# A decoder step in f32: unused matmuls ahead of TensorE's first two transposed tiles, and one eviction of the up-projection moved ahead of a weight's low part

## The chip, the core and the metric

The kernel runs on one core of a Trainium2 chip. The metric is the device time of one execution in microseconds (us), given as the median of three runs. A core has TensorE (PE in the rows; its weight loads, which overlap matmuls, are PEld), VectorE (DVE), ScalarE (ACT), GpSimd (POOL) and SyncE (SP), which run their own instruction streams and meet at semaphores. TensorE alone writes the eight banks of PSUM; VectorE and ScalarE read them.

## What is computed

One layer of a hybrid decoder for 1024 prompt tokens and 32 sample tokens (8 sequences of 4), all of it in float32. Cut to what matters here:

```python
h = rmsnorm(x, g_mix_pre)
z = h @ w_in                      # pool | (q,k,v) x 3 groups | gates
pool_out = pool_mixer(z[..., :POOL_WIDTH], ...)
attn = dilated attention of three head groups, combined by their softmax denominators
merged = sigmoid(gate_pool) * (pool_out @ w_branch_pool) + sigmoid(gate_attn) * (attn @ w_branch_attn)
x = x + rmsnorm(merged @ w_out, g_mix_post)
up = rmsnorm(x, g_ffn_pre) @ ffn_w_up          # (1056, 1024) @ (1024, 5632)
c = ffn_conv_b + causal depthwise conv of width 3 over up
act = gelu(c[..., :D_FF]) * c[..., D_FF:]
x = x + rmsnorm(act @ ffn_w_down, g_ffn_post)
```

Outputs are both groups' rows and the updated states (pool rows, keys, values, the last two rows of up).

## The kernel before

**Number format.** A float32 product is made of three matmuls on rounded operands: each operand is split into a high part (`..._hi`, made by ScalarE's copy into the fp32r type) and a low part (`..._lo`, VectorE's subtraction of the high part from the original), and hi·hi, hi·lo and lo·hi are summed in PSUM. A few places, the attention's products among them, use plain f32 operands.

**The start.** SyncE loads the token tiles (`xr`, 128 x 1024) and the quarters of `w_in` (`qw_stage`). For each tile ScalarE squares and sums (L1600, L1602), VectorE makes the reciprocal and the normed tile `hn` (L2051, L2057), TensorE transposes it in eight 128 x 128 pieces (`turn_tile`, L1124), ScalarE copies the high part out of PSUM (`hT_hi`, L1582) and VectorE makes the low part (`hT_lo`, L2065). `v_slot(0, n)` (L1152) then makes the values of tile n in 24 matmuls of 256 columns; it needs tile n's low part and, for n = 0, the eight split quarters of the weight (ScalarE L1612, VectorE L2082). TensorE's own list is: tile 0, tile 1, then for n = 0 to 8 `v_slot(0, n)` and the transposes of tile n + 2. GpSimd's list begins with a memset of `eps` (L921), whose semaphore `pool_set` ScalarE waits for. ScalarE's and VectorE's lists are written by hand too and fixed: on ScalarE, `square(2)` and the copy of tile 1 stand behind the eighth weight quarter.

**Up.** The 1024 x 5632 product `up` goes over FC = 22 column blocks f, each a pair of 128 channels (the two halves that the gate multiplies). A block is one step of Winograd's form of Strassen's 2 x 2 scheme: seven products of half the rows and half the depth, in TensorE's order 1, 2, 6, 7, 4, 5, 3, each of 24 matmuls of 264 columns (4 depth steps x 3 part pairs x 2 column halves, L1448). A product may begin only when the bank it writes has been evicted, and when its weight's low part is there. The evictions are VectorE's `c11`, `with_p6`, `with_p7`, `c21`, `c22`, `c12`; `c21` (L2566) adds product 4 to a sum in SBUF and thereby frees banks 0 and 1, which product 3 writes next; `c12` (L2571 to L2573) frees them again after product 3, for product 2 of the next block. TensorE's order around them:

```python
product(4, q + 4, slot[4], 0).then_inc(p_done, 1)
turn_tails(f - 1)
pe.wait_ge(c_out, f * 7 + (U0 + 2))
product(5, q + 5, slot[5], 4).then_inc(p_done, 1)
pe.wait_ge(c_out, f * 7 + (U0 + 4))          # c21
product(3, q + 6, slot[6], 0).then_inc(p_done, 1)
```

The next block's weights are prepared meanwhile. `low_weights(f * 7 + 7, ...)` and `low_weights(f * 7 + 8, ...)` (L2486) are VectorE's low parts for products 1 and 2 of block f + 1; they wait for ScalarE's high parts (L1874), which stand on ScalarE behind `tails_out` (L1963), and that waits for TensorE's `turn_tails` (L1431). GpSimd forms the sums of weight quarters that the scheme needs (`ws_sum`, L1038 to L1046). VectorE does the convolution's two later taps (`near` L2601, `far` L2606) behind ScalarE's first tap (L1945), the gated product (L2616) and, in every second block (even f from 2 to 20, where `pair[1]` is 1), four row sums of the activations (L2625, L2626, L2628, and L2632 near the end). VectorE's list for a block is the function `up(f, r, ...)` under `@block.vector`. The loop over f = 1 to 20 runs four blocks a turn; f = 0 and f = 21 stand apart.

**Down** follows: seven products of the same scheme over 22 depth steps (L1517), bound by TensorE.

Of the kernel before, what the change touches and what calls it, by code (L numbers as in the profile page):

```python
# [23 lines left out]
P = 128  # L24
# [73 lines left out]
def build(nc, io):  # L98
    ctx = ExitStack()
    with ctx:  # L100
        def sem(name):
            return ctx.enter_context(nc.semaphore(name))
# [107 lines left out]
        qkT = [sb(f"qkT{s}", [P, 4, P]) for s in range(3)]  # L210
# [148 lines left out]
        PS = ctx.enter_context(nc.psum_tensor("PS", [P, 8, 512], F32))  # L359
# [76 lines left out]
        pool_set = sem("pool_set")  # L436
# [481 lines left out]

        @block.gpsimd
        def _(pool):  # L920
            pool.memset(eps[:, :], EPS).then_inc(pool_set, 1)  # L921
            pool.wait_ge(gain_in, 16)
            for dst, src in ((mask[:, :], io["c_mask"].rearrange("p b k -> p (b k)")), (smask[:, :], io["c_smask"]), (count[:, :, :], io["c_count"]),
# [187 lines left out]
        def _(pe):  # L1111
# [8 lines left out]
            def turn_tile(u, tiles, n, s, bank):  # L1120
                pe.wait_ge(hn_ready[u], n + 1)
                pe.wait_ge(ht_done[u], n + 1)
                for c in range(KC):
                    last = pe.transpose(PS[:, bank + c // 4, (c % 4) * P:(c % 4 + 1) * P],  # L1124
                                        tiles[s][:, c * P:(c + 1) * P], ident[:, :])
                last.then_inc(ht_turned[u], 1)
# [48 lines left out]
            def turn_unit(g, u):  # L1175

                n = g * NU + u
                pe.wait_ge(rope_done, g * NTILE + u + 2)
                need(pe, a_qkT, n)
                bank = 6 if g == 2 else 2  # L1180
                if (g, u) == (2, 0):
                    pe.wait_ge(a_pT_hi, 2 * NU)
                for c in range(4):
                    last = pe.transpose(PS[:, bank, c * P:(c + 1) * P], zr[(u + 1) % 3][:, c * P:(c + 1) * P], ident[:, :])  # L1184
                last.then_inc(a_turned, 1)
# [47 lines left out]
            def beat(g, j):  # L1233
# [6 lines left out]
                if 0 <= j - 2 < NU:  # L1240
                    turn_unit(g, j - 2)

            pe.wait_ge(ident_in, 16)
            turn_tile(0, hn, 0, 0, 2)
            turn_tile(0, hn, 1, 1, 4)
            for n in range(NTILE):
                v_slot(0, n)
# [789 lines left out]
        def _(dve):  # L2037
# [446 lines left out]
            def low_weights(q, slot, src):  # L2484
                dve.wait_ge(w_hi, q + (U0 + 1))
                dve.tensor_tensor(wr_lo[slot][:, :, :], src, wr_hi[slot][:, :, :].bitcast(F32), ALU.subtract).then_inc(w_lo, 1)  # L2486

            def quarter(f, r, a, h, place):
                low_weights(f * 7 + place, (7 * r + place) % 4, tw_stage[a][:, h * HK:(h + 1) * HK, :])

            def summed(f, r, n, place):
                low_weights(f * 7 + place, (7 * r + place) % 4, ws_sum[n - 1][:, :, :])
# [8 lines left out]
            def low_t(count, n, b):  # L2501
                dve.wait_ge(t_hi_done, U0 + count)
                dve.tensor_tensor(t_lo[n][:, :, b * BH:(b + 1) * BH], t_sum[n][:, :, b * BH:(b + 1) * BH],  # L2503
                                  t_hi[n][:, :, b * BH:(b + 1) * BH].bitcast(F32), ALU.subtract).then_inc(t_lo_done, 1)
# [43 lines left out]
            def c11(f):  # L2548
                dve.wait_ge(p_done, f * 7 + (U0 + 2))
                dve.wait_ge(u_out, f + (U0 + 1))  # L2550
                dve.tensor_tensor(cext[0][:, 2:2 + HALF].rearrange("p (b t) -> p b t", b=2), PS[:, 0:2, 0:BH], p1[:, :, :],
                                  ALU.add).then_inc(c_out, 1)

            def with_p6(f):
                dve.wait_ge(p_done, f * 7 + (U0 + 3))
                dve.tensor_tensor(u2[:, :, :], PS[:, 4:6, 0:BH], p1[:, :, :], ALU.add).then_inc(c_out, 1)

            def with_p7(f):
                dve.wait_ge(p_done, f * 7 + (U0 + 4))
                dve.wait_ge(c_out, f * 7 + (U0 + 2))  # L2560
                dve.tensor_tensor(u3[:, :, :], PS[:, 2:4, 0:BH], u2[:, :, :], ALU.add).then_inc(c_out, 1)

            def c21(f):
                dve.wait_ge(p_done, f * 7 + (U0 + 5))
                dve.wait_ge(c_out, f * 7 + (U0 + 3))
                dve.tensor_tensor(cext[1][:, 2:2 + HALF].rearrange("p (b t) -> p b t", b=2), PS[:, 0:2, 0:BH], u3[:, :, :],  # L2566
                                  ALU.add).then_inc(c_out, 1)
# [19 lines left out]
            def c12(f):  # L2587
                dve.wait_ge(p_done, f * 7 + (U0 + 7))
                dve.wait_ge(c_out, f * 7 + (U0 + 5))
                right_half(0, 0, 1, u2).then_inc(c_out, 1)  # L2590

            def edges(f):
                dve.wait_ge(chist_t, f + 1)
                for x in range(2):
                    edge = dve.tensor_copy(samples(cext[x][:, 2 + TP:CW_], 6)[:, :, 0:2],
                                           PS[:, 6, x * P:x * P + 2 * NB].rearrange("p (b t) -> p b t", t=2))
                edge.then_inc(cedge, 1)

            def near(f, a):
                dve.wait_ge(conv0[a], f + 1)  # L2600
                dve.scalar_tensor_tensor(cacc[a][:, 2:CW_], cext[a][:, 1:CW_ - 1], taps[1][:, bass.ds(f + a * FC, 1)],  # L2601
                                         cacc[a][:, 2:CW_], ALU.mult, ALU.add).then_inc(conv_step, 1)

            def far(f, a):
                dve.wait_ge(conv_step, f * 2 + (2 - a))
                dve.scalar_tensor_tensor(cacc[a][:, 2:CW_], cext[a][:, 0:CW_ - 2], taps[0][:, bass.ds(f + a * FC, 1)],  # L2606
                                         cacc[a][:, 2:CW_], ALU.mult, ALU.add).then_inc(conv_done[a], 1)
# [12 lines left out]
            def row_sums(i):  # L2620

                a11, a21, a22 = cact[0][:, 0:DQ], cact[0][:, DQ:TP], cact[1][:, DQ:TP]
                dve.wait_ge(act_ready, i * 2 + 2)
                dve.wait_ge(row_out, i * 16 + ROW_OUT)
                dve.tensor_tensor(row_sum[:, 0, :], a21, a22, ALU.add).then_inc(row_step, 1)  # L2625
                dve.tensor_tensor(row_sum[:, 2, :], a11, a21, ALU.subtract).then_inc(row_step, 1)  # L2626
                dve.wait_ge(row_step, i * 4 + (ROW_STEP + 1))
                dve.tensor_tensor(row_sum[:, 1, :], row_sum[:, 0, :], a11, ALU.subtract).then_inc(row_step, 1)  # L2628
# [5 lines left out]
            def up(f, r, first=False, last=False, pair=None):  # L2634

                if not first:
                    near(f - 1, 1)
                    c12(f - 1)
                    summed(f, r, 3, 3)
                    far(f - 1, 1)  # L2640
                if first:
                    dve.wait_ge(t_sums, TS0 + 5)
                    low_t(5, 2, 1)
                    low_t(6, 3, 1)
                    c11(f)
                    quarter(0, 0, 1, 1, 4)
                    low_t(4, 4, 0)
                    low_t(7, 4, 1)
                    with_p6(f)
                    low_t(8, 1, 1)  # L2650
                    summed(f, r, 4, 6)
                    low_weights(7, 3, tw_stage[0][:, 0:HK, :])
                    edges(f)
                else:
                    quarter(f, r, 1, 1, 4)
                    near(f - 1, 0)
                    far(f - 1, 0)
                    summed(f, r, 1, 5)
                    dve.wait_ge(conv_done[0], f)
                    c11(f)  # L2660
                    dve.wait_ge(conv_done[1], f)
                    edges(f)
                    with_p6(f)
                    summed(f, r, 4, 6)
                    gated_up(*pair)
                with_p7(f)
                if pair and pair[1]:
                    row_sums(pair[0])
                if not last and not first:
                    low_weights(f * 7 + 7, (7 * r + 7) % 4, tw_stage[0][:, 0:HK, :])  # L2670
                c21(f)
                if not last:
                    low_weights(f * 7 + 8, (7 * r + 8) % 4, tw_stage[0][:, HK:KC, :])
                else:
                    low_down(0)
                c22(f, first)
                if not last:
                    low_weights(f * 7 + 9, (7 * r + 9) % 4, ws_sum[1][:, :, :])
                if pair and pair[1]:
                    last_row_sum(pair[0])  # L2680
# [112 lines left out]
            for s in range(5, NDOWN):  # L2793
# [4 lines left out]
                n, m = divmod(s, FM)  # L2798
# [41 lines left out]
```

## Time and profile before

| | |
|---|---|
| median of 3 runs | 1479.74 us (1479.66 to 1479.76) |
| profiled execution | 1480.35 us, of it 1478.3 us from its first to its last instruction (the span) |
| TensorE matmul busy | 1446.8 us, 98% of the span |
| VectorE busy | 1003.6 us, 68% |
| ScalarE, GpSimd busy | 584.9 us, 475.8 us |
| chain that ended last | PE 89%, DVE 5%, ACT 2%, issue 2%, DMA 1% |
| chain, largest lines | L1448 28%, L1276 17%, L1517 13% |

The profile is of one execution. A busy time is the sum of an engine's instruction times; an idle stretch of TensorE is given with what ended it. The stretch of up goes from 760 to 1240 us after the start of the span.

### The profile page before, as it was taken

The numbers are of one execution on the slowest core, as the hardware profiler recorded it, in microseconds if no ns is written. First come the engines' busy times: TensorE is split into PE (matmuls) and PEld (weight loads), VectorE is DVE, ScalarE is ACT, GpSimd is POOL, SyncE is SP. The second block draws the span as 40 slices with busy tenths as digits, with TensorE's granted clock in tenths as the row PEclk, the third lists the DMA queues.
The fourth block names the chain that finished last, engine by engine and source line by source line (L and its number), as shares of the span: only waits on it lengthen the run. The fifth ranks groups of instructions, "written<-read, shape, count | busy, mean of one in ns | idle before, by whom it ended". The sixth has DMA issues, their size and how long they took to land.

```text
span 1478.3 us, 25391 instructions
## 1 busy us (share of the span) xinstructions
PE 1446.8 (98%) x9396; PEld 1337.7 (90%) x9396; DVE 1003.6 (68%) x1587; ACT 584.9 (40%) x1067; POOL 475.8 (32%) x405
## 2 busy tenths in 40 slices
PE   7999999999999999999999999999999999999998
PEld 6889999999999999988879999999999998777786
DVE  6566474566687652256678888888888888556587
ACT  7234133233333341134454344344434435334353
POOL 1123225241386647304423424433442441000000
PEclk9999999999999999999999999999999999999999
DMA  8234456452243447725426667666763326875562
GB/s 273 63 96 146 130 158 197 145 184 72 86 149 118 136 155 274 267 79 176 176 83 222 224 211 243 217 219 212 264 228 121 109 67 212 305 265 173 166 220 101
DMA packets 159880, 256.58 MB, mean 174 GB/s; under 512 B 18115, under 2 KB 112065, under 8 KB 157487
## 3 DMA queue, kind: packets, MB, share of 16 engines
q1 hardware_dynamic: 146023, 209.74, 44.5%
q0 software_dynamic: 13488, 45.15, 7.8%
q8 instruction: 53, 0.87, 0.2%
q10 hardware_dynamic: 288, 0.59, 0.1%
q14 instruction: 28, 0.23, 0.0%
HBM read 202.23 MB, written 97.41 MB: 203 GB/s over the span
## 4 chain that ended last, share of the span: by engine, by line
PE 89%; DVE 5%; ACT 2%; issue 2%; DMA 1%; POOL 0%; SPq 0%; DVEq 0%; ACTq 0%; POOLq 0%
PE PS L1448 28%; PE PS L1276 17%; PE PS L1517 13%; PE PS L1171 9%; PE PS L1404 6%; PE PS L1152 5%; PE PS L1228 2%; PE PS L1200 1%; PE PS L1525 1%; PE PS L1214 1%; PE PS L1376 1%; PE PS L1133 1%; PE PS L1184 1%; PE PS L1124 1%; DVE h_lo L2503 0%
## 5 line engine op out<-in xcount | busy, mean ns | idle before, releaser
L1448 PE MATMUL PS<-h_lo,wr_hi 128*128 128x264 f32 x1056 | 216.0, 284 | 0.0
L1448 PEld LDWEIGHTS PS<-h_lo,wr_hi 128*128 128x128 f32 x1056 | 164.3, 188 | 0.0
L1448 PE MATMUL PS<-h_hi,wr_hi 128*128 128x264 f32 x704 | 147.3, 290 | 7.8 <-DVE cext L2566 6.7
L1448 PE MATMUL PS<-t_hi,wr_hi 128*128 128x264 f32 x704 | 149.4, 290 | 2.7 <-issue 2.7
L1448 PE MATMUL PS<-t_hi,wr_lo 128*128 128x264 f32 x704 | 145.4, 284 | 0.0
L2540 DVE TENSOR_TENSOR down_lo<-down_stage,down_hi 128x1024 fp32r<-128x1024 f32 x77 | 92.6, 1223 | 63.4 <-ACT down_hi L1930 62.9
L1930 ACT ACTIVATE down_hi<-down_stage 128x1024 fp32r<-128x1024 f32 x77 | 81.1, 1059 | 111.9 <-PE PS L1525 72.4
L1448 PEld LDWEIGHTS PS<-h_hi,wr_hi 128*128 128x128 f32 x704 | 109.0, 189 | 13.8 <-DVE wr_lo L2486 7.7
L1517 PE MATMUL PS<-down_hi 128*128 128x512 f32 x308 | 120.7, 392 | 0.1
L1517 PE MATMUL PS<-down_lo,down_hi 128*128 128x512 f32 x308 | 120.6, 391 | 0.0
L1517 PE MATMUL PS<-down_hi,down_lo 128*128 128x512 f32 x308 | 120.4, 391 | 0.0
L1448 PEld LDWEIGHTS PS<-t_hi,wr_hi 128*128 128x128 f32 x704 | 109.9, 189 | 3.6 <-issue 3.1
L1448 PEld LDWEIGHTS PS<-t_hi,wr_lo 128*128 128x128 f32 x704 | 109.9, 188 | 0.0
L2204 DVE TENSOR_TENSOR tw_lo<-tw_stage,tw_hi 128x1024 fp32r<-128x1024 f32 (+1 forms) x28 | 53.8, 1923 | 80.0 <-ACT tw_hi L1685 79.9
L1448 PE MATMUL PS<-h_hi,wr_lo 128*128 128x264 f32 x528 | 107.6, 285 | 0.0
L2486 DVE TENSOR_TENSOR wr_lo<-tw_stage,wr_hi 128x512 fp32r<-128x512 f32 x66 | 64.9, 984 | 59.6 <-ACT wr_hi L1874 59.6
L1276 PE MATMUL PS<-hT_hi,tw_hi 128*128 128x352 f32 x480 | 104.6, 326 | 0.0
L1276 PE MATMUL PS<-hT_hi,tw_lo 128*128 128x352 f32 x480 | 103.5, 323 | 0.0
L1276 PE MATMUL PS<-hT_lo,tw_hi 128*128 128x352 f32 x480 | 103.3, 323 | 0.0
L1088 POOL DMA_DIRECT2D acts<-cact x22 | 12.2, 557 | 278.5 <-DVE cact L2617 264.8
L1945 ACT ACTIVATE cacc<-cext,cols 128x1072 f32<-128x1072 f32 x44 | 56.6, 1287 | 74.0 <-DVE cext L2573 71.7
L1276 PEld LDWEIGHTS PS<-hT_hi,tw_hi 128*128 128x128 f32 x480 | 81.4, 189 | 1.3
(350 smaller groups left out, 3673.0 us busy)
## 6 DMA issues: line engine op xcount, KB each, us to landing
tw_stage<-in_ffn_w_up SPq DMA_DIRECT2D x88, 256.0 KB, 4.7
out_k_s<-in_cache_k_w SPq DMA_DIRECT2D x8, 2044.0 KB
out_v_s<-in_cache_v_w SPq DMA_DIRECT2D x8, 2044.0 KB
qb<-zs SPq DMA_DIRECT2D x24, 512.0 KB, 5.3
acts<-cact POOLq DMA_DIRECT2D x22, 528.0 KB, 10.1
w_pair<-in_ffn_w_down SPq DMA_DIRECT2D x22, 512.0 KB, 4.7
wsum<-w_pair POOLq DMA_DIRECT2D x22, 512.0 KB, 5.1
asum<-row_sum POOLq DMA_DIRECT2D x11, 1024.0 KB, 6.0
```

Source lines behind the costliest of these rows:

```text
L1152: last = pe.matmul(PS[:, bank, 0:GW], tokens(x, 0, n, k), w[:, k, :], start=(k == 0 and i == 0), stop=(k == KC - 1 and i == 2))
L1171: last = pe.matmul(PS[:, bank, :], tokens(x, g, j - 1, k), w[:, k, :], start=(k == 0 and i == 0), stop=(k == KC - 1 and i == 2))
L1228: last = pe.matmul(PS[:, 7, h * DH:(h + 1) * DH], PTm[:, h, blk * P:(blk + 1) * P], vr[(n - 1 + blk) % 10][:, h * DH:(h + 1) * DH], start= ...
L1276: last = pe.matmul(PS[:, bank + b, 0:BW], w[s][:, k, :], x[:, k, b * BW:(b + 1) * BW], start=(k == 0 and j == 0), stop=(k == kc - 1 and j ...
L1404: last = pe.matmul(PS[0:rows, 2 * (i % 2) + b, :], x, w[:, k, b * 512:(b + 1) * 512], start=(k == 0 and j == 0), stop=(k == KC - 1 and j = ...
L1448: last = pe.matmul(PS[:, bank + b, 0:BH], w[slot][:, k, :], x[:, k, b * BH:(b + 1) * BH], start=(k == 0 and j == 0), stop=(k == HK - 1 and ...
L1517: mm = pe.matmul(PS[:, bank_of(n, t), :], x[:, 0, rows], w[:, 1, :], start=(m == 0 and j == 0), stop=(m == FM - 1 and j == 2))
L1930: act.activation(d_hi[s % NWD], d_stage[s % NWD], ACT.Copy).then_inc(wd_hi_done, 1)
L1945: act.activation(cacc[a][:, 2:CW_], cext[a][:, 2:CW_], ACT.Identity, scale=taps[2][:, bass.ds(f + a * FC, 1)], bias=cb[:, bass.ds(f + a * ...
L2204: dve.tensor_tensor(tw_lo[s][:, 0:kc, :], tw_stage[s][:, 0:kc, :], tw_hi[s][:, 0:kc, :].bitcast(F32), ALU.subtract).then_inc(tw_lo_done, 1)
L2486: dve.tensor_tensor(wr_lo[slot][:, :, :], src, wr_hi[slot][:, :, :].bitcast(F32), ALU.subtract).then_inc(w_lo, 1)
L2540: dve.tensor_tensor(d_lo[s % NWD], d_stage[s % NWD], d_hi[s % NWD].bitcast(F32), ALU.subtract).then_inc(wd_lo_done, 1)
```

## The change

It has two parts. At the start, GpSimd first fills `qkT[0]` (128 x 512, f32; a buffer of the attention, not used until later) with ones, and TensorE multiplies two 128 x 128 pieces of it 36 times ahead of the first tile's transposes and 24 times between those and the second tile's. The products go to bank 7 and nothing reads them. In up, for f = 1 to 20, `c21` goes ahead of `low_weights(f * 7 + 7, ...)`; f = 0 and f = 21 keep their order.

```diff
         @block.gpsimd
         def _(pool):
+            pool.memset(qkT[0][:, :, :], 1.0)
             pool.memset(eps[:, :], EPS).then_inc(pool_set, 1)
...
+            def idle_products(n):
+                for i in range(n):
+                    pe.matmul(PS[:, 7, 0:P], qkT[0][:, 0, :], qkT[0][:, 1, :], start=True, stop=True)
+
+            pe.wait_ge(pool_set, 1)
+            idle_products(36)
             pe.wait_ge(ident_in, 16)
             turn_tile(0, hn, 0, 0, 2)
+            idle_products(24)
             turn_tile(0, hn, 1, 1, 4)
...
                 with_p7(f)
                 if pair and pair[1]:
                     row_sums(pair[0])
+                c21(f)
                 if not last and not first:
                     low_weights(f * 7 + 7, (7 * r + 7) % 4, tw_stage[0][:, 0:HK, :])
-                c21(f)
                 if not last:
```

VectorE's instructions in an even block of the loop, from the third row sum to `c22` (`cext` is the convolution's input, `u` the sums in SBUF, `wr_lo` and `wr_hi` the weight's parts; by this stage `a_turned` counts finished products, `a_out` evictions and `a_qkT` high parts). Before:

```order
L2628 TENSOR_TENSOR row_sum<-row_sum,cact_213 128x512 [waits ident_in]
L2485 REGISTER_ALU
L2486 TENSOR_TENSOR wr_lo_233<-tw_stage_67,wr_hi_229 128x512 [waits a_qkT]
L2566 TENSOR_TENSOR cext_211<-PS,u_218 128x528 [waits a_out,a_turned]
L2485 REGISTER_ALU
L2486 TENSOR_TENSOR wr_lo_234<-tw_stage_67,wr_hi_230 128x512 [waits a_qkT]
L2583 TENSOR_TENSOR u_225<-PS,u_225 128x528 [waits a_turned]
```

And of the change:

```order
L2636 TENSOR_TENSOR row_sum<-row_sum,cact_213 128x512 [waits ident_in]
L2574 TENSOR_TENSOR cext_211<-PS,u_218 128x528 [waits a_out,a_turned]
L2493 REGISTER_ALU
L2494 TENSOR_TENSOR wr_lo_233<-tw_stage_67,wr_hi_229 128x512 [waits a_qkT]
L2493 REGISTER_ALU
L2494 TENSOR_TENSOR wr_lo_234<-tw_stage_67,wr_hi_230 128x512 [waits a_qkT]
L2591 TENSOR_TENSOR u_225<-PS,u_225 128x528 [waits a_turned]
```

The eviction now stands directly behind the row sum, and the two low parts follow one another with no eviction between them.

TensorE's first instructions (`hn_99` and `hn_100` are the two buffers of the normed tile). Before:

```order
L1124 MATMUL PS<-ident,hn_99 128x128 [waits ht_done0,hn_ready0,ident_in]
L1124 MATMUL PS<-ident,hn_99 128x128 x7
L1124 MATMUL PS<-ident,hn_100 128x128 [waits ht_done0,hn_ready0]
L1124 MATMUL PS<-ident,hn_100 128x128 x7
L1152 MATMUL PS<-wv_hi,hT_hi 128x256 [waits qw_lo,ht_done0]
```

And of the change:

```order
L1246 MATMUL PS<-qkT_128 128x128 [waits pool_set]
L1246 MATMUL PS<-qkT_128 128x128 x35
L1125 MATMUL PS<-ident,hn_99 128x128 [waits ht_done0,hn_ready0,ident_in]
L1125 MATMUL PS<-ident,hn_99 128x128 x7
L1246 MATMUL PS<-qkT_128 128x128 x24
L1125 MATMUL PS<-ident,hn_100 128x128 [waits ht_done0,hn_ready0]
L1125 MATMUL PS<-ident,hn_100 128x128 x7
L1153 MATMUL PS<-wv_hi,hT_hi 128x256 [waits qw_lo,ht_done0]
```

Both transposed tiles now have products ahead of them in TensorE's list, and those wait only for `pool_set`.

## Rows read from the trace of the kernel before

**Rows 1.** TensorE's waits: line, releaser, us in total, times, longest

```profile
PE PS L1448 <- DVE cext L2566: 6.7, 11, 1.0
...
PE PS L1404 <- DVE wo_lo L2389: 1.0, 1, 1.0
```

**Rows 2.** Timeline of TensorE: start us, us, line, count [idle before <-releaser]

```profile
8.60 1.94 PE L1124 MATMUL PS<-ident,hn 128*128 128x128 f32 x8 [8.60 <-DVE hn L2057]
12.65 1.97 PE L1124 MATMUL PS<-ident,hn 128*128 128x128 f32 x8 [2.12 <-DVE hn L2057]
...
15.70 0.34 PE L1152 MATMUL PS<-wv_hi,hT_hi 128*128 128x256 f32 x1
...
18.11 1.10 PE L1124 MATMUL PS<-ident,hn 128*128 128x128 f32 x8
19.24 0.38 PE L1152 MATMUL PS<-wv_hi,hT_hi 128*128 128x256 f32 x1
...
22.20 1.03 PE L1124 MATMUL PS<-ident,hn 128*128 128x128 f32 x8
```

**Rows 3.** Timelines of ScalarE and VectorE, 10 to 18 us

```profile
10.99 1.01 ACT L1582 ACTIVATE hT_hi<-PS 128x1024 fp32r<-128x1024 f32 x1
13.62 1.54 ACT L1612 ACTIVATE wv_hi<-qw_stage 128x256 fp32r<-128x256 f32 x4 [1.62 <-DMA qw_stage<-in_w_in]
...
16.77 1.28 DVE L2057 SCALAR_TENSOR_TENSOR hn<-xr,rstd,gb 128x1024 f32<-128x1024 f32 x1
```

**Rows 4.** Timeline of VectorE in one even block, f = 2

```profile
822.70 0.69 DVE L2628 TENSOR_TENSOR row_sum<-row_sum,cact 128x512 f32<-128x512 f32 x1
824.75 1.71 DVE L2486 TENSOR_TENSOR wr_lo<-tw_stage,wr_hi 128x512 fp32r<-128x512 f32 x1 [1.36 <-ACT wr_hi L1874]
826.38 0.70 DVE L2566 TENSOR_TENSOR cext<-PS,u 128x528 f32<-128x528 f32 x1
827.00 1.14 DVE L2486 TENSOR_TENSOR wr_lo<-tw_stage,wr_hi 128x512 fp32r<-128x512 f32 x1
828.06 0.69 DVE L2583 TENSOR_TENSOR u<-PS,u 128x528 f32<-128x528 f32 x1
...
831.16 1.34 DVE L2601 SCALAR_TENSOR_TENSOR cacc<-cext,cols,cacc 128x1072 f32<-128x1072 f32 x1 [0.46 <-ACT cacc L1945]
```

**Rows 5.** Timeline of TensorE around products 3 (f = 2) and 2 (f = 3)

```profile
826.22 0.40 PE L1448 MATMUL PS<-t_hi,wr_lo 128*128 128x264 f32 x2
827.21 0.51 PE L1448 MATMUL PS<-h_hi,wr_hi 128*128 128x264 f32 x2 [0.58 <-DVE cext L2566]
...
833.37 0.51 PE L1448 MATMUL PS<-h_hi,wr_hi 128*128 128x264 f32 x2
```

**Rows 6.** Timeline of GpSimd in the block f = 2

```profile
822.25 2.29 POOL L1038 TENSOR_TENSOR ws_sum<-tw_stage 128x512 f32<-128x512 f32 x1
824.62 1.29 POOL L1041 TENSOR_TENSOR ws_sum<-ws_sum,tw_stage 128x512 f32<-128x512 f32 x1
825.87 1.72 POOL L1042 TENSOR_TENSOR ws_sum<-tw_stage,tw_stage 128x512 f32<-128x512 f32 x1
```

**Rows 7.** Timeline of GpSimd, the memset of `eps`

```profile
0.88 0.10 POOL L921 MEMSET eps<- 128x1 f32 x1 [0.29 <-POOLq L2832]
```

**Rows 8.** GpSimd by line: count | busy us, mean ns | idle before

```profile
L1080 POOL MEMSET chist<- 128x256 f32 x1 | 0.3, 312 | 5.3 <-PE PS L1404 5.3
```

**Rows 9.** TensorE by line and shape: count | busy us, mean ns | idle before

```profile
L1228 PE MATMUL PS<-vr,PTm 128*128 128x64 f32 x280 | 33.9, 270 | 0.0
L1214 PE MATMUL PS<-ident,Pm 128*128 128x128 f32 x140 | 20.4, 281 | 0.3 <-ACT Pm L1636 0.3
```

**Rows 10.** Timeline of TensorE in the attention, plain f32 products

```profile
218.04 1.90 PE L1228 MATMUL PS<-vr,PTm 128*128 128x64 f32 x16
```

**Rows 11.** Chain that ended last, in order of time: start us, us, what

```profile
802.65 14.76 PE PS L1448 x120
...
839.68 5.85 PE PS L1448 x48
```

## The prediction

> **What bounds the kernel now.** TensorE: the page has it busy for 98% of the span, and the chain that ended last runs through it for 89%. So I read its waits first. At the start it waits 8.6 us for the first normed tile and 2.1 us for the second [rows 2]. In up it waits 6.7 us, in 11 places, for one VectorE line, the eviction `c21`; the other lines' waits come to 1 us or less but for one of the entry into up, which the change leaves alone [rows 1]. What the change can touch is thus known: the slow clock at the start, and those 11 waits.
>
> *The start.* From 12.65 us to 15.70 TensorE began eight transposes and six matmuls of 256 columns, one every 0.22 us (the eight alone took 1.97); from 19.24 to 22.20 it began 24 such matmuls, one every 0.12 [rows 2]. That is TensorE at 1.2 GHz and then at 2.4; before it rose at 15.70 it had worked without a gap for 3.05 us. (The clock column shows 1.00 here too; the spacing of the matmuls is the better witness.) But look at what it meets next: at 18.11 us it transposes the third tile, whose `hn` ran from 16.77 to 18.05 us on VectorE [rows 3]. That hangs on ScalarE, which stood still for 1.62 us until a weight landed at 13.62 us [rows 3] and then worked through its list. None of it waits for TensorE. A faster second tile reaches the same wall at 18.05.
>
> *Up.* In every second block (even f, 10 times from f = 2 to 20; the eleventh wait is at f = 0, which keeps its order) VectorE's row sums end at 823.39, it idles, makes product 1's low part from 824.75 for 1.71 us, then `c21` at 826.38; product 3 begins at 827.21, where its turn was at 826.22 + 0.24 = 826.46 [rows 4, 5]. In odd blocks, without row sums, `c21` is in time.
>
> The low part itself needs some 0.6 us. It took 1.71 as GpSimd's sum L1041 ran until 825.9; the next low part ended at 828.14, 0.55 after GpSimd's L1042 at 827.6 [rows 4, 6]. VectorE's operations with two operands in SBUF and GpSimd's sums exclude each other; `c21`, with one operand in PSUM, took its 0.70 us beside L1042.
>
> **Part 1, the unused products.** GpSimd's memset of 128x512 comes ahead of `eps`, whose memset was at 0.88 us [rows 7]. A memset of 128x256 took 0.31 us [rows 8]; twice the size takes 0.5 to 0.6 by that. ScalarE, which waits for `eps`, loads a table before it needs it, so the later `eps` costs nothing; TensorE begins at about 1.55 us.
>
> What does one product cost? `weigh_values` (L1228) and `turn_probs` (L1214) go over the same heads and blocks with one call each, yet the trace has 280 matmuls of the one and 140 of the other [rows 9]: a plain f32 product is carried out as two matmuls, a transpose as one. 16 of L1228, with 64 columns, took 1.90 us, 0.109 each without the last one's tail [rows 10]; matmuls of 256 rounded columns follow at 0.12 [rows 2]. Ours with 128 columns lie between: 0.217 to 0.24 us a product at 2.4 GHz, I take 0.23, and 0.42 at 1.2 GHz. The Trainium skill ("FP8 and Floating Point Precision", TensorE Precision Notes) says that true FP32 takes four passes through the array; the trace agrees that it is more than one (280 against 140). By that rule a product takes 4 x 128 columns, 0.213 us as an estimate, and the sum below would be +2.2 us in place of +3.1.
>
> If the clock rises after 3.05 us of work as before, 7.3 products are slow and end at 4.6 us; the other 28.7 take 6.6 and end at 11.2. So TensorE comes to the first tile at 11.2 instead of 8.60. Its eight transposes take 0.9 us now, and ScalarE's `hT_hi`, at 10.99 before, goes from 12.3 to 13.3: still ahead of the 13.62 at which the weight lands [rows 3], so nothing is lost yet. But 24 more products take 5.5 us, 12.1 to 17.6. The second tile's transposes, at 12.65 before, end at 18.5; its 24 matmuls end at 21.4; the third tile's transposes (its `hn` ready since 18.05) end at 22.3. There TensorE stood at 19.24 before: **+3.1 us**. ScalarE and VectorE keep up (`hT_hi` of the second tile from 18.7, its low part by 20.9), and since what TensorE still has to wait for outside up is 1.0 us at most in one place [rows 1], the delay stays. Bounds: 0, if a product is as cheap as one matmul (all then ends before 8.6 and 12.65; a gain is excluded by the wall at 18.05), and +4.9, if the clock rises only as long after the first product as it did before, from 8.60 to 15.70: then 17 products are slow, and the 36 end at 13.05, 1.85 later.
>
> **Part 2, c21 first.** No instruction is added or removed. `c21` runs when product 4 is done, at about 823.6, in VectorE's idle 1.36 us, and is done at 824.3, ahead of the 824.75 at which the high part releases VectorE [rows 4]: it delays nothing behind it. Product 3 then begins at 826.46, 0.75 us earlier.
>
> What is late next is `c12`, which product 2 of the next block waits for. Product 2 began at 833.37, while 48 matmuls (5.85 us, [rows 11]) from 826.46 on end at 832.3. So an even block can win 1.05 us, and wins as much of it as `c12` moves. Its chain: low part 1 ends at 826.46 as before; low part 2 follows directly, at 826.4 instead of 827.00, and ends at 827.05 if GpSimd does not get in between; `c22` starts at 827.0 instead of 828.06. Then GpSimd's L1042 and L1046 run until 829.4, the low part behind `c22` waits for them and ends at 830.0, the last row sum at 830.6, and `near` starts there instead of at 831.16 [rows 4]. So `c12` and product 2 come **0.6 us** earlier. In odd blocks `c21` costs no wait; but 120 matmuls took 14.76 us, where 2.5 times 5.85 is 14.63 [rows 11]: product 2 waits a little for `c12` there too. The second low part that no longer waits for GpSimd clears that: **0.15 us**. Sum: 10 x (0.6 + 0.15) = **-7.5 us**. Bounds: 0 (rival C) and 10 x (1.05 + 0.15) = -12.
>
> **Sum.** +3.1 - 7.5 = -4.4 us. The profiled execution took 1480.35 us, 1478.3 of it span, and lies 0.6 above the median of 1479.74; against the median that makes **1475.3**.
>
> **The rivals.**
> - *B, the products fit.* Were a product one matmul, or the clock up early enough, the tiles are in time, and part 1 costs and brings nothing: -7.5, 1472.2 us. For it: 36 and 24 at 0.12 fill just the two gaps. Against: the 280.
> - *C, slower: GpSimd gets between the low parts.* When low part 1 ends at 826.46, L1042 has been waiting since 825.87. If it goes first, low part 2 ends at 828.2, and `c22` and `c12` stand where they stood. Product 3 begins earlier, but product 2 waits at 833.37 as before: part 2 wins nothing, in odd blocks likewise, and part 1's +3.1 is left: 1482.8 us. It decides at the handover between two back-to-back VectorE operations. The rows speak against it: L1038 stood ready at 822.25 and took 2.29 us where the others take 1.3, so it did not begin while row sum followed row sum at 822.70, but after the last, at 823.3 [rows 4, 6]. The Trainium skill ("SBUF — State Buffer", SBUF: two separate sides) has the pair held for the whole instruction, the loser fully blocked; read strictly, the waiting sum would be next, which is this rival.
> - *D, the clock rises late.* +4.9 - 7.5 = -2.6, 1477.1 us. For it: the first transposes, 8.60 to 10.5 us, raised nothing.
> - *E, all of 1.05 is won*, as VectorE's chain is shorter still: 3.1 - 12 = -8.9, 1470.8 us.
>
> **How the numbers follow.** Forecast 0.50; B 0.17; C 0.15; D 0.13; E 0.05. 0.2% is 2.96 us, about what a measurement can tell. Forecast, B and E are faster by more: 0.72. D lies within: 0.13. C is slower: 0.15. The range goes from E to a little above D, 1471.0 to 1478.5, and leaves out C and part of E.
>
> **What would show it.** The recorded matmuls of the new line: 120, not 60; the first tile's transposes at about 11.2 us and the second's at 17.6; TensorE's first matmul behind the third tile's transposes at 22.3 instead of 19.24. In up, no wait for `c21` in even blocks and `c21` ahead of both low parts; the second low part at 0.7 us instead of 1.15; product 2 waiting about 0.4 us for `c12`. Wrong would be: second low parts that still take 1.1 us and product 2 where it was (C), or tiles transposed at 8.6 and 12.65 (B).

## The result, and the profile after

The changed kernel takes **1483.36 us** (median of 14 runs, 1482.66 to 1484.69), the kernel before 1479.80 beside it (14 runs, 1479.38 to 1481.20). The ratio is 1.0023, 95% interval [1.0016, 1.0031]: slower by 3.6 us, where 1475.3 was forecast. Rival C came true, to within 0.6 us of its number (1482.8).

| | before | after |
|---|---|---|
| profiled execution, its span | 1480.35, 1478.3 us | 1484.00, 1482.1 us |
| TensorE busy | 1446.8 us | 1458.3 us |
| VectorE busy | 1003.6 us | 1015.2 us |
| GpSimd busy | 475.8 us | 477.2 us |
| first matmul of L1448 (after: L1456) | 759.98 us | 763.57 us |
| last matmul of that line | 1239.15 us | 1242.91 us |

The last two rows divide the loss: 3.59 us lie ahead of up, and up itself took 479.17 us before and 479.35 after. So the products cost what the whole change costs, and the moved eviction is worth nothing. VectorE is busy for 11.6 us more with no instruction added; 10.8 of them are in the low parts of the weights, before and after (count | busy us, mean ns | idle before):

```profile
L2486 DVE TENSOR_TENSOR wr_lo<-tw_stage,wr_hi 128x512 fp32r<-128x512 f32 x66 | 64.9, 984 | 59.6 <-ACT wr_hi L1874 59.6
L2494 DVE TENSOR_TENSOR wr_lo<-tw_stage,wr_hi 128x512 fp32r<-128x512 f32 x66 | 75.7, 1172 | 24.4 <-ACT wr_hi L1882 24.4
```

That is waiting inside instructions, as will be seen.

Timeline of TensorE of the changed kernel, the start (columns as in [rows 2]):

```profile
1.53 10.97 PE L1246 MATMUL PS<-qkT 128*128 128x128 f32 x72 [1.53 <-POOL eps L922]
12.34 1.04 PE L1125 MATMUL PS<-ident,hn 128*128 128x128 f32 x8
13.21 5.52 PE L1246 MATMUL PS<-qkT 128*128 128x128 f32 x48
18.57 1.04 PE L1125 MATMUL PS<-ident,hn 128*128 128x128 f32 x8
19.37 0.36 PE L1153 MATMUL PS<-wv_hi,hT_hi 128*128 128x256 f32 x1
...
22.31 1.03 PE L1125 MATMUL PS<-ident,hn 128*128 128x128 f32 x8
23.10 0.36 PE L1153 MATMUL PS<-wv_hi,hT_hi 128*128 128x256 f32 x1
```

36 products are 72 matmuls, 24 are 48. The first tile waits for them until 12.34 (8.60 in [rows 2]), the second until 18.57 (12.65). At 23.10 TensorE begins what it began at 19.24 before: 3.86 us later.

The same view by stretches (stretch, busy time and count, granted clock, DMA share, GB/s; a matmul over an edge counts on both sides), line L1246 alone:

```profile
1.53:7.21 5.68, 5.68 (x27) 1.00 0.92 284
7.21:12.34 5.13, 5.13 (x47) 1.00 1.04 401
```

Up to 7.21 us they follow each other at 0.21 us, then at 0.11: TensorE at 1.2 GHz and at 2.4. (The clock column shows 1.00 for both; the spacing tells them apart.) It had worked for 5.68 us without a gap when the clock rose.

TensorE's waits of the changed kernel, the line that answers to [rows 1]:

```profile
PE PS L1456 <- DVE cext L2581: 9.3, 11, 0.9
```

The waits for `c21` are gone but for one of 0.2 us in block 0. (That block's order is unchanged; its wait was 1.05 us before, and is 0.2 in `e1_part1` too.) In their place stand as many for L2581, the last piece of `c12`, which product 2 waits for: 0.7 to 0.9 us in each of the ten even blocks, and 0.55 behind block 0. Timeline of VectorE in the block f = 2 of the changed kernel, as [rows 4]:

```profile
826.25 0.68 DVE L2636 TENSOR_TENSOR row_sum<-row_sum,cact 128x512 f32<-128x512 f32 x1
827.12 0.71 DVE L2574 TENSOR_TENSOR cext<-PS,u 128x528 f32<-128x528 f32 x1 [0.18 <-PE PS L1456]
828.35 3.37 DVE L2494 TENSOR_TENSOR wr_lo<-tw_stage,wr_hi 128x512 fp32r<-128x512 f32 x2 [0.52 <-ACT wr_hi L1882]
831.64 0.69 DVE L2591 TENSOR_TENSOR u<-PS,u 128x528 f32<-128x528 f32 x1
...
834.73 1.33 DVE L2609 SCALAR_TENSOR_TENSOR cacc<-cext,cols,cacc 128x1072 f32<-128x1072 f32 x1 [0.45 <-ACT cacc L1953]
```

And of GpSimd, as [rows 6]:

```profile
825.80 2.29 POOL L1039 TENSOR_TENSOR ws_sum<-tw_stage 128x512 f32<-128x512 f32 x1
828.17 1.29 POOL L1042 TENSOR_TENSOR ws_sum<-ws_sum,tw_stage 128x512 f32<-128x512 f32 x1
829.42 1.74 POOL L1043 TENSOR_TENSOR ws_sum<-tw_stage,tw_stage 128x512 f32<-128x512 f32 x1
```

`c21` does run in the idle gap, ahead of the 828.35 at which the high part releases VectorE. But the two low parts then take 3.37 us together. The first waits for L1042 (begun 0.18 earlier, until 829.46). When it ends, near 830.0, GpSimd's L1043 has been waiting since 829.42 and goes first; the second low part waits for it too. L1043 was inside its record for 1.74 us where 1.3 is a sum's own time. Take off the 3.57 us by which the program is late here (product 2 at 836.94 against 833.37): the second low part ends near 828.1 (828.14 before), `c22` starts at 828.07 (828.06) and `near` at 831.16 (831.16). Nothing behind `c21` moved.

From 829.93 to 836.94 the chain that ended last runs over VectorE and ScalarE (changed kernel, start us, us, what):

```profile
829.93 0.39 DVE wr_lo L2494
...
831.64 0.69 DVE u L2591
...
833.30 1.29 ACT cacc L1953
...
836.33 0.39 DVE cext L2580
836.72 0.11 DVE cext L2581
836.82 0.12 issue
836.94 6.14 PE PS L1456 x48
```

### The profile page after: what moved, and what is told of

Same layout as the page of the kernel before. It is cut to its first block, busy times and chain, and to the rows that moved or that the text cites. A ratio compares the mean times of both kernels' runs of the same rounds, so it can differ in the third digit from the quotient of the medians.

```text
span 1482.1 us, 25632 instructions
## 1 busy us (share of the span) xinstructions
PE 1458.3 (98%) x9516; PEld 1352.4 (91%) x9516; DVE 1015.2 (68%) x1587; ACT 583.8 (39%) x1067; POOL 477.2 (32%) x406
## 4 chain that ended last, share of the span: by engine, by line
PE 86%; DVE 6%; issue 4%; ACT 3%; DMA 0%; DVEq 0%; POOL 0%; ACTq 0%; SPq 0%; POOLq 0%
PE PS L1456 24%; PE PS L1284 17%; PE PS L1525 13%; PE PS L1172 9%; PE PS L1412 6%; PE PS L1153 5%; PE PS L1229 2%; PE PS L1201 1%; PE PS L1533 1%; PE PS L1215 1%; PE PS L1384 1%; PE PS L1134 1%; PE PS L1246 1%; ACT cacc L1953 1%; PE PS L1185 1%
## 5 line engine op out<-in xcount | busy, mean ns | idle before, releaser
L1456 PE MATMUL PS<-h_lo,wr_hi 128*128 128x264 f32 x1056 | 216.6, 285 | 0.0
L1456 PEld LDWEIGHTS PS<-h_lo,wr_hi 128*128 128x128 f32 x1056 | 165.1, 189 | 0.0
L1456 PE MATMUL PS<-h_hi,wr_hi 128*128 128x264 f32 x704 | 146.3, 288 | 9.7 <-DVE cext L2581 9.3
L1456 PE MATMUL PS<-t_hi,wr_hi 128*128 128x264 f32 x704 | 150.1, 291 | 2.3 <-issue 2.3
L1456 PE MATMUL PS<-t_hi,wr_lo 128*128 128x264 f32 x704 | 146.1, 285 | 0.0
L1456 PEld LDWEIGHTS PS<-h_hi,wr_hi 128*128 128x128 f32 x704 | 109.0, 189 | 13.7 <-issue 10.9
L1456 PEld LDWEIGHTS PS<-t_hi,wr_hi 128*128 128x128 f32 x704 | 110.7, 190 | 3.1 <-issue 2.6
L1456 PEld LDWEIGHTS PS<-t_hi,wr_lo 128*128 128x128 f32 x704 | 110.6, 189 | 0.0
L1456 PE MATMUL PS<-h_hi,wr_lo 128*128 128x264 f32 x528 | 107.4, 285 | 0.0
L2494 DVE TENSOR_TENSOR wr_lo<-tw_stage,wr_hi 128x512 fp32r<-128x512 f32 x66 | 75.7, 1172 | 24.4 <-ACT wr_hi L1882 24.4
```

The costliest lines, as they stand in the source:

```text
L1456: last = pe.matmul(PS[:, bank + b, 0:BH], w[slot][:, k, :], x[:, k, b * BH:(b + 1) * BH], start=(k == 0 and j == 0), stop=(k == HK - 1 and ...
```

## The experiments

Theory: (1) the products push the start into the list that hangs on ScalarE and cost some 3.5 us; (2) moving `c21` pays only if the next eviction, `c22`, comes earlier too, and a sum of GpSimd between the low parts forbids it. The rivals stand in each expectation. The `before` of each comparison ran on the same chip as the experiment: 1480.47 us for `e1` to `e4`, 1480.11 for `e5` to `e8`, 1479.80 for `e9` to `e11`, 1479.84 for `e12`. On the first of these chips its runs are the most spread, 1479.32 to 1483.01; on the others they lie within 1.2 us.

### Each part alone

`e1_part1`: the products, without the move of `c21`.

> The unused products alone (36 and 24), c21 where it was before. Theory: part 1 carries the whole change, since TensorE comes to its third tile about 3.6 us late and never catches up: +3.5 us, 1483.3. Rival: the products are harmless and the moved eviction costs the time: 1479.8.

Measured: 1484.77 us (9 runs), ratio 1.0028 [1.0018, 1.0037]: +4.3. Up begins at 762.62 us in its profile, where that of the kernel without products begins between 759.20 and 760.14 in the seven profiles that leave the start alone. This part alone costs as much as the whole change, within the two intervals. Its profiled execution took 1483.86 us, and up lasts 1.00 us longer in it than before, by one block (below). What makes the median 0.9 more than that execution is not shown.

`e2_part2`: the move of `c21`, without the products.

> The moved eviction alone, no unused products. Theory: product 3 begins 0.75 us earlier in even blocks, but GpSimd's third sum goes between the two low parts, c22 and c12 stay where they were and product 2 waits about 0.9 us: 0.0 us within 0.5, 1479.8. Rival (the eviction's place costs the time): +3.5, 1483.3. My forecast before the result: -7.5, 1472.3.

Measured: 1482.89 us, ratio 1.0009 [0.9999, 1.0019]. But the median says little: of 12 runs five lie at 1479.54 to 1480.01, where the theory had them all, six at 1482.67 to 1484.11, near the rival's 1483.3, and one at 1485.93. Neither foresaw two groups. The profiled execution is of the second group (1482.67), and its waits for `c12` are 0.88 us in most even blocks, 1.77 in three. One of the three, VectorE:

```profile
950.82 2.01 DVE L2626 TENSOR_TENSOR row_sum<-cact 128x512 f32<-128x512 f32 x1
952.75 1.78 DVE L2628 TENSOR_TENSOR row_sum<-row_sum,cact 128x512 f32<-128x512 f32 x1
954.46 0.69 DVE L2566 TENSOR_TENSOR cext<-PS,u 128x528 f32<-128x528 f32 x1
```

and GpSimd:

```profile
950.96 1.31 POOL L1038 TENSOR_TENSOR ws_sum<-tw_stage 128x512 f32<-128x512 f32 x1
952.36 1.63 POOL L1041 TENSOR_TENSOR ws_sum<-ws_sum,tw_stage 128x512 f32<-128x512 f32 x1
```

Here L1038 was not held through the row sums (1.31 us, not 2.29): it got in ahead of the second one, and another sum ahead of the third, so `c21` starts 3.64 us behind the second row sum (1.47 in the changed kernel). Three such blocks at 0.89 us make 2.7, which is as far as this execution lies above the first group. So part 2 alone is worth 0 or costs some 3 us, and the one profile says by who wins one handover; of the first group there is no profile. The same handover went to GpSimd in one block of `e1_part1`'s profile, whose wait for `c21` was 1.61 us there and 0.52 to 0.58 in the other nine: its up took 480.17 us, 1.00 more than before.

### Which operation between the low parts

`e4_sum_waits`: part 2, and L1042 waits until both low parts are done.

```diff
+                if not isinstance(f, int) or f:
+                    pool.wait_ge(w_lo, f * 7 + (U0 + 2))
                 pool.tensor_tensor(ws_sum[2][:, :, :], x11, x21, ALU.subtract)
```

(For the first block, f = 0 of the sums, the wait is left out.)

> The moved eviction, and GpSimd's third sum of a block waits until the second low part is done. Theory (GpSimd gets between the two low parts): the second low part takes 0.7 us and not 1.2 to 1.7, c22 begins 0.6 to 1.0 us earlier and product 2 too: -5 to -9 us, 1471 to 1475. Rival (the second low part waits for ScalarE or c22 for product 5): unchanged, 1479.8.

Measured: **1474.56 us** (1474.33 to 1474.77), ratio 0.9957 [0.9944, 0.9970]: -5.9. VectorE:

```profile
825.57 1.28 DVE L2488 TENSOR_TENSOR wr_lo<-tw_stage,wr_hi 128x512 fp32r<-128x512 f32 x2
826.77 0.70 DVE L2585 TENSOR_TENSOR u<-PS,u 128x528 f32<-128x528 f32 x1
```

The two low parts take 1.28 us instead of 3.37, with nothing added but that wait: the 2.1 us were GpSimd's. Some wait for `c12` is left (6.0 us in nine places, 0.7 in each of eight even blocks).

`e5_c22_first`: part 2, and `c22` ahead of the second low part.

```diff
-                if not last:
+                if first:
                     low_weights(f * 7 + 8, (7 * r + 8) % 4, tw_stage[0][:, HK:KC, :])
-                else:
+                if last:
                     low_down(0)
                 c22(f, first)
+                if not last and not first:
+                    low_weights(f * 7 + 8, (7 * r + 8) % 4, tw_stage[0][:, HK:KC, :])
```

> The moved eviction, and c22 also goes ahead of the second low part, so that no subtraction that GpSimd can hold up stands between product 5 and c22. Theory: c22 begins when product 5 is done, about 1.3 us earlier than before in even blocks; the low part and the row sum behind c22 then hold up the convolution's tap, so c12 comes about 0.6 us earlier: -6 to -9 us, 1471 to 1474. Rival (c12 hangs on ScalarE or on TensorE, not on where c22 stands): unchanged, 1480.

Measured: **1469.95 us** (1469.40 to 1470.45), ratio 0.9931 [0.9917, 0.9944]: -10.2, more than the -6 to -9 expected. Up takes 469.29 us. `c22` has one operand in PSUM and takes its 0.69 us beside GpSimd's sum L1046 (826.62 to 828.36); the second low part comes when GpSimd is through. (In this kernel only TensorE's instructions write PSUM; that no other engine could is not shown.) VectorE:

```profile
826.04 1.17 DVE L2486 TENSOR_TENSOR wr_lo<-tw_stage,wr_hi 128x512 fp32r<-128x512 f32 x1
827.13 0.69 DVE L2583 TENSOR_TENSOR u<-PS,u 128x528 f32<-128x528 f32 x1
...
828.49 0.68 DVE L2486 TENSOR_TENSOR wr_lo<-tw_stage,wr_hi 128x512 fp32r<-128x512 f32 x1
829.09 0.68 DVE L2486 TENSOR_TENSOR wr_lo<-ws_sum,wr_hi 128x512 fp32r<-128x512 f32 x1
```

The profile lists no wait of TensorE in blocks 2 to 21. This is what the moved `c21` could have won.

`e10_c22_only`: the same for `c22`, with `c21` left where it was.

> The kernel before with c22 alone ahead of the second low part: low part 1, c21, c22, low part 2. Theory: product 3 still waits 0.7 us for c21 in ten even blocks; only what product 2 waited for c12 goes, 0.18 us in even blocks and 0.15 in odd ones: 0 to -3.5 us, and the waits for c21 stay at about 6.7 us in all. So the moved c21 is needed for the rest of the -10 us. Rival: all of the loss sat in the second low part ahead of c22, and the move of c21 is worth nothing: -8 to -10 us.

Measured: 1486.00 us, ratio 1.0042 [1.0028, 1.0056]: **+6.2**. Both theory (0 to -3.5) and rival missed. TensorE waits for `c21` in nearly every block, 13.8 us in 20 places: 1.1 to 1.4 us in even blocks, 0.2 in odd ones.

```profile
827.01 0.51 PE L1448 MATMUL PS<-h_hi,wr_hi 128*128 128x264 f32 x2 [1.36 <-DVE cext L2566]
```

VectorE shows why:

```profile
820.87 2.00 DVE L2626 TENSOR_TENSOR row_sum<-cact 128x512 f32<-128x512 f32 x1
822.80 1.77 DVE L2628 TENSOR_TENSOR row_sum<-row_sum,cact 128x512 f32<-128x512 f32 x1
824.49 1.77 DVE L2486 TENSOR_TENSOR wr_lo<-tw_stage,wr_hi 128x512 fp32r<-128x512 f32 x1
826.19 0.69 DVE L2566 TENSOR_TENSOR cext<-PS,u 128x528 f32<-128x528 f32 x1
```

Again GpSimd got in among the row sums, here in all ten even blocks, and all three held-up operations lie ahead of `c21`. In these runs the two moves don't add: `c22` alone +6.2, `c21` alone 0 to +3, both -10.2. What `c22` alone is worth where GpSimd's sum is held through the row sums, as in the kernel before, is not shown.

`e6_clear_path`: `e5_c22_first`, the fourth row sum directly behind the third, and the third low part behind `c12`.

```diff
                     c12(f - 1)
+                    low_weights(f * 7 + 2, (7 * r + 2) % 4, ws_sum[1][:, :, :])
...
                     row_sums(pair[0])
+                    last_row_sum(pair[0])
```

(both taken from their old places at the block's end).

> As e5_c22_first, and the last row sum goes directly behind the other three and the third low part (for product 6) behind c12, so that the tap behind c22 waits for ScalarE alone. Theory: product 2 has no wait left in the blocks 1 to 20: 10 x (1.05 + 0.15) = -12 us, at least -9: 1468 to 1471. Rival (VectorE has too much to do in a block, the time comes out elsewhere): no faster than e5_c22_first.

Measured: 1483.76 us, ratio 1.0023 [1.0013, 1.0033]: +3.7: the theory missed, and the rival (no faster than `e5_c22_first`) was right about the time, though not about its place. VectorE:

```profile
825.06 1.66 DVE L2632 TENSOR_TENSOR row_sum<-cact,row_sum 128x512 f32<-128x512 f32 x1
826.64 0.69 DVE L2566 TENSOR_TENSOR cext<-PS,u 128x528 f32<-128x528 f32 x1
```

The fourth row sum takes 0.68 us at the block's end in the changed kernel, where nothing waits for it; ahead of `c21` it takes 1.66, and TensorE waits 12.0 us for `c21`, in nine places. (One of the nine is block 0's; the eight others take 1.36 to 1.38 each.) Here an operation with two operands in SBUF, ahead of an eviction without slack, is paid for twice, by its own time and by GpSimd's. The move of the third low part was not tried apart from this.

### The handover at the row sums

`e12_c21_after_sums`: part 2, and GpSimd's first sum waits for the third row sum.

```diff
+                if row is not None:
+                    pool.wait_ge(row_step, row * 4 + (ROW_STEP + 3))
                 pool.tensor_tensor(ws_sum[0][:, :, :], x21, x22, ALU.add)
...
-                    sums(f + 2)
+                    sums(f + 2, i if x == 1 else None)
```

> The moved eviction alone, and GpSimd's first sum of a block (L1038) waits for VectorE's third row sum, so that it cannot get in among the row sums. Theory: the two groups of times of the moved eviction alone come from that one handover; with it settled, every even block waits 0.88 us for product 2 and none 1.77: one group of times, 1479.5 to 1480.2 us, 0 to -0.5 against the kernel before. Rival: the two groups come from elsewhere (the handover between the two low parts, or the start): runs at 1482.7 and more remain, and so do waits of 1.77 us.

Measured: 1475.06 us (1474.58 to 1475.35), ratio 0.9967 [0.9954, 0.9979]. One group of times, and no wait of 1.77, as the theory asks. The times alone prove less: the move alone was not run on this chip, where the kernel before spread over 1.0 us, and on the chip of `e2_part2` that kernel spread over 3.7. What ties the waits of 1.77 to the handover is that they stand in just the three blocks where L1038 got in. But 0.88 was forecast for the waits, and they are 0.37: -4.8 us instead of 0 to -0.5. Timeline of VectorE in that run:

```profile
824.87 2.39 DVE L2488 TENSOR_TENSOR wr_lo<-tw_stage,wr_hi 128x512 fp32r<-128x512 f32 x2 [0.52 <-ACT wr_hi L1876]
```

And of GpSimd:

```profile
823.55 1.28 POOL L1040 TENSOR_TENSOR ws_sum<-tw_stage 128x512 f32<-128x512 f32 x1 [1.24 <-DVE row_sum L2630]
824.92 1.80 POOL L1043 TENSOR_TENSOR ws_sum<-ws_sum,tw_stage 128x512 f32<-128x512 f32 x1
```

The semaphore starts the first sum at 823.55; in the changed kernel it began near 823.2, 1.3 us ahead of its end at 828.09, less the 3.57. It now ends at 824.83, as the first low part arrives (824.87), which is not held; one sum lies between the low parts instead of one ahead of each. So a first sum that starts 0.3 us later saves TensorE 0.5 us in each pair of blocks.

### The start

`e3_half`: 18 and 12 products instead of 36 and 24, `c21` where it was.

> Part 1 alone with 18 and 12 products in place of 36 and 24. At two matmuls each they end at about 7 and 12.5 us, before the tiles are there at 8.6 and 12.65. Theory: the second tile's matmuls run at the fast clock from 13.8 us, but the third tile's wait at 18.1 takes the gain: 0 within 0.5 us, 1479.8. Rival: the filling costs by itself, in proportion: +1.8. Second rival: the fast clock pays: -1.5 to -2.

Measured: 1480.58 us, ratio 0.9998 [0.9989, 1.0007]: no change, as expected. TensorE:

```profile
1.53 7.20 PE L1246 MATMUL PS<-qkT 128*128 128x128 f32 x36 [1.53 <-POOL eps L922]
8.56 1.04 PE L1125 MATMUL PS<-ident,hn 128*128 128x128 f32 x8
...
17.90 1.09 PE L1125 MATMUL PS<-ident,hn 128*128 128x128 f32 x8 [1.24 <-DVE hn L2065]
```

The products fit ahead of the tile, the clock is up at 7.64 us, the first 24 value matmuls end early, and TensorE stands 1.24 us before the third tile. That is the wall at 18.05.

`e7_early_tile`: no products; ScalarE's `square(2)` goes ahead of the last four weight quarters, VectorE's `norm(2)` ahead of their low parts. `e8_early_tile_18_12`: both.

```diff
+            square(2)
             for k in range(4, KC):
                 split_qw(0, 0, k)
-            square(2)
...
+            norm(2)
             for k in range(4, KC):
                 low_qw(0, 0, k)
-            norm(2)
```

> No unused products and no moved eviction: only ScalarE's squares and VectorE's norm of the third tile go ahead of the last four quarters of the first weight, so that the third tile is there about 3 us earlier. Theory (TensorE at the slow clock was itself nearly as late as the third tile): -0.3 us, within 0.5 of before.

> As e7_early_tile, with 18 and 12 unused products. Theory (the wall of the third tile took what the fast clock gave): now the second tile's matmuls end at about 16.6 us and the third tile is there, so TensorE is 1.2 to 2 us ahead: -1.2 to -2 us, 1478 to 1479. Rival (the fast clock at the start is worth nothing to this kernel): as e7_early_tile.

Measured: 1479.68 us, ratio 0.9998 [0.9989, 1.0007], and **1478.23 us** (1478.03 to 1478.56), ratio 0.9988 [0.9979, 0.9997]: -0.4, which the interval does not tell from nothing, and -1.9. With the wall gone the fast clock pays; without the products the slow one is the bound. Fourth tile of `e8_early_tile_18_12`, at 22.20 us in [rows 2]:

```profile
20.65 1.03 PE L1125 MATMUL PS<-ident,hn 128*128 128x128 f32 x8
```

### What adds up

`e11_change_c22`: the whole change, and `c22` first as in `e5_c22_first`. `e9_all_best`: `e5_c22_first` and `e8_early_tile_18_12` together.

> The whole change as it was (36 and 24 products, c21 first), and c22 ahead of the second low part. Theory: the two parts add: +3.5 of the products, -10.2 of up with both evictions first: -6.7 us (about 1473.3). No TensorE wait for c21 or c12 in up. Rival: the later start shifts up's phase against GpSimd and the gain is as small as with the moved c21 alone: 0 to +4 us.

> The earlier second tile with 18 and 12 products (-1.9 us), and c21 and c22 both ahead of the second low part with c21 ahead of the first too (-10.2 us). If the two gains lie in different stages and each only shifts TensorE's later work, they add: about -12 us (1468 us). If the order at a handover between VectorE and GpSimd depends on the exact phase that the start sets, some of up's gain is lost: -3 to -10 us. Rival: the unused products cost something later that the short start hides: less than -10 us.

Measured: 1473.35 us, ratio 0.9955 [0.9941, 0.9968], -6.4 against -6.7 expected; and **1467.79 us** (1467.68 to 1468.07), ratio 0.9919 [0.9905, 0.9932], -12.0 against -12. `e9_all_best` is faster than both kernels, by 12.0 and 15.6 us. Part 1 and part 2 act in different stages, and their effects add.

## Why the prediction was wrong

- **What bounds the kernel**: right. The two places named, the slow start and the 11 waits for `c21`, are where the experiments gain (-1.9 us at the start, -10.2 in up); the wall at 18.05 is shown by `e3_half` and by its removal in `e8_early_tile_18_12`.
- **A product is two matmuls**: right, 72 for 36. At the high clock 47 take 5.13 us (the stretches above), 0.218 us a product where 0.23 was taken. The Trainium skill's four passes ("FP8 and Floating Point Precision", TensorE Precision Notes) make 0.213 as an estimate; the trace agrees within 3%. Rival B falls. The row given for it was loosely read: at 0.12 us each, 36 fill 4.3 of the 7.05 us ahead of the first tile, and 24 take 2.9 where 2.1 were idle.
- **The sum of part 1, +3.1**: 3.6, mis-sized in one term. The clock was taken to rise after 3.05 us of work; it rose after 5.68, so 13.5 products ran at 0.42 us, not 7.3. That brings TensorE to the first tile at 12.34 instead of 11.2 (rival D, with a still later rise, had 13.05). Shorter products took some back: the matmuls behind the second tile's transposes began at 19.37 (18.5 forecast), behind the third's at 23.10 (22.3), 3.86 us late, and 3.59 are left where up begins. ScalarE's `hT_hi` slipped to 13.41, at no cost to the sum. The term is not one number: in the profile of `e1_part1`, with the same products, the clock rose after 4.14 us, and the same matmul began at 22.35, 3.11 us late.
- **`c21` first delays nothing and product 3 begins at once**: right; no wait for `c21` is left in blocks 1 to 21, and product 3 follows product 5 without a gap.
- **"Low part 2 follows directly ... if GpSimd does not get in between"**: this step failed, and with it 10 x 0.75 = 7.5 us. GpSimd did get in: the second low part took 1.78 us and not 0.7, `c22` started at 828.07 in the time of [rows 4] and not at 827.0, and product 2 waits 0.7 to 0.9 us in all ten even blocks. The condition was named and priced, as rival C, and given 0.15; C's 1482.8 is 0.6 below the result, 0.5 of it by part 1's term. `e4_sum_waits` shows it to be the cause: with the order of that handover forced, 5.9 us come.
- **Odd blocks, 0.15 each**: not won either, by the same step. There the first low part is not held, and GpSimd's sum still goes between the two. VectorE and GpSimd in the block f = 3 of the changed kernel:

```profile
850.41 2.40 DVE L2494 TENSOR_TENSOR wr_lo<-tw_stage,wr_hi 128x512 fp32r<-128x512 f32 x2 [0.52 <-ACT wr_hi L1882]
850.48 1.78 POOL L1043 TENSOR_TENSOR ws_sum<-tw_stage,tw_stage 128x512 f32<-128x512 f32 x1
```

The first of the two takes 0.70 us by its own record, the second 1.78. Up is as long as before, 479.35 against 479.17 us.
- **Why C was set too low.** The rows cited against it were true, but of row sums. In [rows 4, 6] L1038 arrives while row sum follows row sum, none held up, and is held for two of them. Between two low parts that follow one another the sum went first in all twenty blocks of the changed kernel: in the ten even ones the first low part had itself been held by a sum, in the ten odd ones it had not. Behind a VectorE operation that was held by a sum, the waiting sum went first wherever the profiles have such a place (row sums of 2.01 and then 1.78 us, low parts of 3.37 together). Behind a row sum that was not held it went either way: the next row sum in [rows 6], GpSimd's sum in every even block of `e4_sum_waits`. Ahead of each low part stands a register instruction, and none between the row sums; whether that opens the door was not tried. The Trainium skill ("SBUF — State Buffer", SBUF: two separate sides) has the pair held for a whole instruction; the traces agree, every held operation waiting out the other's. The prediction's strict reading of it, that the waiting sum is next, came out at the low parts, and not at the row sums of [rows 4, 6]. That a reading of the rule gave the other outcome was worth more than 0.15.
- **Rival E's 1.05 us an even block** was there to be had: `e5_c22_first` wins 10.2 us, by an order in which the second low part is not ahead of `c22`.

## What to carry to other kernels

Before an instruction is moved ahead, list what then stands next to each other on two engines that exclude each other, and ask who is waiting at each handover. Between two operations that the other engine can hold up, put one that it can't (here an eviction from PSUM): it uses the time that the other engine takes. Filling an engine with unused work to raise its clock pays only if what it waits for is early as well; otherwise it meets the same wait, and too much of it is a delay.

## What the runs showed of the hardware

- **One handover goes either way, and decides several microseconds.** In eight of the ten even blocks of most profiles L1038 starts 0.13 to 0.16 us behind the second row sum. In the kernel before, the changed kernel, `e3_half`, `e7_early_tile` and `e8_early_tile_18_12` it was held all eight times (2.29 us); in `e4_sum_waits`, `e5_c22_first`, `e6_clear_path`, `e9_all_best` and `e11_change_c22` it got in all eight times (1.30); in `e2_part2` 3 of 8, in `e1_part1` 1 of 8. (In `e10_c22_only` its place shifts, and it got in in all ten; in `e12_c21_after_sums` a semaphore holds it back.) The records don't tell the cases apart: the start is 0.13 to 0.16 us behind the second row sum in both. That it is a race is shown by `e2_part2`, where one execution has both; what tips it stays open.
- **The same unbroken work raised the clock at different times**: after 5.68 us in the changed kernel, 4.14 in `e1_part1`, 6.11 in `e3_half`, 4.98 in `e9_all_best` and 2.87 in `e8_early_tile_18_12`, all beginning at 1.53 us with the same matmuls. What makes the difference was not tried.
- **Waits inside instructions look like work.** VectorE's busy time rose by 11.6 us with no instruction added. Where a group's mean (1.172 us for the low parts above) exceeds the shortest record of the same operation and shape (0.68), waiting is in it.
